# Holding back x4 and the rows of x until the third pair of slabs has landed, with 18 products in the first clock fill and 6 in the fill at the gate

### Which function is being tuned?

```python
h = rms_norm(x, pre_norm)
u, g_ssm, xc, bc, cc, g_conv, r_ssm, r_conv = split(h @ w_in)
y = s5_ssm(u, ...)                       # a scan over all earlier positions
y = gelu(y); y = y * sigmoid(y @ w_glu + b_glu) * silu(g_ssm)
z = bc * causal_dwconv3(cc * xc) * silu(g_conv)
merged = sigmoid(r_ssm) * (y @ w_ssm_out) + sigmoid(r_conv) * (z @ w_conv_out)
x = x + rms_norm(merged @ w_o, post_norm)
e = (p @ w_ple) * sigmoid(x @ w_ple_gate)
x = x + rms_norm(e, ple_norm)
```

### What was edited?

The issue of block 4 now waits until the third part of `wu` (the third pair of slab and weight) has landed. Rows 0 and 1 of x are issued behind block 4 and no longer behind the fourth pair. The first fill has 18 products and no longer 22, the fill at the gate 6 and no longer 3.

```diff
-    WARM_UP, IN_WAIT = 22, 3
+    WARM_UP, IN_WAIT = 18, 6
...
+                if u == ("x", SLAB_BLOCKS):
+
+                    wait_raw(sp, ("wu", 2))
                 cols = half_cols(1) if n < 2 else slice(0, D)
                 sp.dma_start(slot(u)[:, cols], src[:, cols]).then_inc(raw_full[n % RAW], 16)
-                for b in {("wu", 3): (0, 1), ("x", 5): (2, 3), ("x", 7): (4, 5, 6, 7)}.get(u, ()):
+                for b in {("x", 4): (0, 1), ("x", 5): (2, 3), ("x", 7): (4, 5, 6, 7)}.get(u, ()):
                     rows_in(b)
```

### What did one profiled run look like?

The page is one execution under the profiler, slowest core; times in us unless marked ns, Lnnn a source line. Parts: engine busy times, 40 slices in busy tenths (PEclk is TensorE's granted clock), DMA queues, the critical chain, the costliest instruction groups (busy, mean ns, idle before and its releaser), DMA issues.

```text
span 220.4 us, 3799 instructions; the slowest of 8 cores (219.0 to 220.4 us)
## 1 busy us (share of the span) xinstructions
PE 209.2 (95%) x1428; PEld 175.8 (80%) x1428; DVE 186.1 (84%) x464; ACT 90.4 (41%) x153; POOL 1.8 (1%) x8
## 2 busy tenths in 40 slices
PE   8999998999999999999999999999999999979970
PEld 8988886888999997444549998999998888766860
DVE  0668999999995999999999999617579999989955
ACT  2557487800838413001010100224369764867440
POOL 1000000100000000000000000000000000000000
PEclk9999999999999999999999999999999999996997
DMA  5999999999999489899989999999999999960002
GB/s 131 327 294 313 323 331 339 340 326 335 328 300 274 157 221 260 274 259 311 295 241 260 266 278 280 258 280 399 303 326 344 333 333 331 320 242 12 3 0 95
DMA packets 16866, 58.63 MB, mean 266 GB/s; under 512 B 1872, under 2 KB 2256, under 8 KB 16848
## 3 DMA queue, kind: packets, MB, share of 16 engines
q1 hardware_dynamic: 16704, 58.13, 84.4%
q10 hardware_dynamic: 144, 0.26, 0.4%
HBM read 57.86 MB, written 0.52 MB: 265 GB/s over the span
## 4 chain that ended last, share of the span: by engine, by line
PE 46%; DVE 38%; DMA 7%; issue 3%; ACT 2%; SPq 2%; DVEq 0%; ACTq 0%
PE banks L1305 18%; PE banks L1277 8%; PE banks L1278 8%; PE banks L1279 8%; DMA raw<-in_w_units 7%; DVE rot L1041 5%; DVE rot L705 5%; DVE tree L705 4%; DVE ring_lo L705 2%; SPq L433 2%; PE banks L1376 2%; PE banks L1392 1%; DVE s_i L1061 1%; DVE rot L1029 1%; DVE tree L961 1%
## 5 line engine op out<-in xcount | busy, mean ns | idle before, releaser
L1305 PEld LDWEIGHTS banks<-hx,raw 128*128 128x128 f32 x576 | 65.0, 191 | 1.1 <-issue 0.9
L1305 PE MATMUL banks<-hx,raw 128*128 128x128 f32 (+1 forms) x576 | 65.7, 275 | 0.0
L705 DVE TENSOR_TENSOR ring_lo<-raw,ring_hi 128x1024 fp32r<-128x1024 f32 (+1 forms) x41 | 45.1, 1129 | 7.1 <-ACT ring_hi L486 6.6
L486 ACT ACTIVATE ring_hi<-raw 128x1024 fp32r<-128x1024 f32 (+1 forms) x41 | 38.4, 976 | 7.8 <-DMA raw<-in_x_slabs 3.8
L1317 PE MATMUL banks<-raw,hx 128*128 128x512 f32 x64 | 28.3, 597 | 0.0
L1317 PEld LDWEIGHTS banks<-raw,hx 128*128 128x128 f32 x64 | 11.9, 190 | 14.3 <-issue 14.1
L542 ACT ACTIVATE gelu_part<-gelu_part 128x128 f32<-128x128 f32 x4 | 1.2, 309 | 35.0 <-DVE gelu_part L1097 35.0
L1277 PE MATMUL banks<-wu_hi,ring_hi 128*128 128x512 f32 x32 | 12.6, 393 | 0.8 <-DVE ring_lo L705 0.8
L1278 PE MATMUL banks<-wu_lo,ring_hi 128*128 128x512 f32 x32 | 12.5, 390 | 0.0
L1279 PE MATMUL banks<-wu_hi,ring_lo 128*128 128x512 f32 x32 | 12.5, 389 | 0.0
L1041 DVE TENSOR_TENSOR_SCAN rot<-small,rot 128x128 f32<-128x128 f32 x32 | 12.4, 458 | 0.0
(11 more groups left out here) (189 smaller groups left out, 362.4 us busy)
## 6 DMA issues: line engine op xcount, KB each, us to landing
raw<-in_w_units SPq DMA_DIRECT2D x87, 512.0 KB, 9.6
rows_x<-in_x_rows SPq DMA_DIRECT2D x8, 512.0 KB, 18.4
raw<-in_x_blocks SPq DMA_DIRECT2D x4, 512.0 KB, 19.9
raw<-in_x_slabs SPq DMA_DIRECT2D x3, 512.0 KB, 12.5
hx<-in_x_ext SPq DMA_DIRECT2D x1, 520.0 KB, 21.7
b_c<-in_b_blk SPq DMA_DIRECT2D x1, 512.0 KB, 8.2
post_row<-in_post_norm SPq DMA_DIRECT2D x1, 512.0 KB, 7.8
ple_row<-in_ple_norm SPq DMA_DIRECT2D x1, 512.0 KB, 8.8
```

The source lines that it names most:

```text
L486: S.activation(hi[:, cols], raw_piece(piece), ACT.Copy).then_inc(hi_done, 1)
L705: return V.tensor_tensor(o, a, b, op)
L1305: last = M.matmul(o[:, cols], w[:, at_k:at_k + P], moving(k), start=(k == 0), stop=(k == k_count - 1))
```

### How long did it take before?

| | before |
|---|---|
| time, median of 3 runs | 221.57 us (221.41 to 221.71) |
| the profiled execution's own time | 222.19 us |
| its span on the slowest core | 220.4 us |
| PE (TensorE) busy | 209.2 us, 95% |
| DVE (VectorE) busy | 186.1 us, 84% |
| ACT (ScalarE) busy | 90.4 us, 41% |
| DMA, mean over the span | 266 GB/s |
| chain that ended last | PE 46%, DVE 38%, DMA 7%, issue 3%, ACT 2%, SPq 2% |
| granted clock of PE, 199.6 to 203.8 us | 0.59 (1.00 in every stretch read before it) |

### What was expected?

TensorE was taken to set the pace up to the scan, then VectorE's scan, then TensorE again. From 221.57 us, 1.6 us for start and wait and 0.1 us for the gate gave 219.9 us, range 218.8 to 221.3.

### Did it help?

The kernel needs nearly the same time, 0.26% less.

The changed kernel takes 221.09 us (median of 10 runs) against 221.57 us before; the ratio is 0.9974, with a 95% interval of 0.9964 to 0.9983. It is faster by 0.26%, some 0.5 us, and not by the 1.7 us that were forecast; the time lies inside the range of 218.8 to 221.3 us that was given with the forecast. Executions in which the cores of one die were disturbed count in the medians and are left out of the ratios.

A forecast was written before the change was run, and what follows sets the result against it.

The forecast's parts named there:

- bounded by VectorE at about 1.6 us: Up to the scan: saved start and old wait, 0.95 + 0.8 = 1.75 us, of which VectorE lets about 1.6 us through.
- The start: First fill: four products fewer free 1.35 us, of which about 0.95 us can be used before the first slab product.
- The price of a product: First fill: each product dropped was taken to save 7.45 / 22 = 0.34 us.
- The old wait of 0.8 us: On the way to the scan: TensorE's only wait, 0.8 us for block 5's remainder, was to come home.
- The last part of `wu`: Transfers before the scan: its landing, starting ScalarE at 19.97 us, some 3 us sooner; VectorE about 1.7 us sooner.
- the gate, where TensorE multiplies ones: Three more products cost about 1 us inside idle 1.48 us; kept clock gains at most 0.5 us, counted 0.1, chance one-third.
- The way to the other side: Transfers: block 4 and first rows land too late, block 5's remainder comes a microsecond later: 222.5 us; slower 0.09.

### Why was the prediction wrong?

The direction was right and the size was not: 0.5 us were measured, about a third of the 1.7 us that were forecast. The cause of the measured 0.5 us: the start of the scan on VectorE is held by two limits that lie side by side, and the change moves both a little. One is TensorE's first slab product plus 62.55 us of work without a gap; the other is the begin of block 5's remainder (the low part that VectorE splits off before TensorE can multiply that block) plus 36.40 us. The first fill of 18 products moves only the first and alone gave a ratio of 1.0004; the order of the transfers moves only the second and alone gave 1.0003; both together, without the longer fill at the gate, gave 0.9975, and the whole change 0.9974. On the 8 cores of the two profiled executions the first limit came forward by 0.48 us and the second by 0.84 us on average, and the scan by 0.64 us. Over all eight traces the first product came 0.41 us sooner with 18 products than with 22, and the remainder 0.81 us sooner in the new order than in the old one.

The prediction had this mechanism, that a sooner start and a sooner remainder must come home together: 0.95 us from the start and 0.8 us from TensorE's wait for the remainder, bounded by VectorE at about 1.6 us. It took three sizes too large. An estimate from the limits of the 8 cores says how much each weighs: with the forecast 0.95 us and 1.7 us on every core the scan would have started 1.26 us sooner on average. So of the 1.0 us that are missing (1.6 against 0.64 us) about 0.6 us lie in the two moves, which were half as large as forecast, and the rest in a wait that most cores did not have.

- The start, forecast 0.95 us sooner: it came 0.48 us sooner on average over the cores (8.03 to 7.55 us). The price of a product was wrong. It was the fill's length over its 22 products, 0.34 us, but in the fill TensorE's rate rises. With windows of 1 us on the kernel before, core 5, its instructions of the fill were (columns: length, PE, PEld, granted clock, DMA share, GB/s):

```profile
5.00:6.00 1.00, 1.00 (x7) 1.00 (x7) 1.00 0.88 208
6.00:7.00 1.00, 1.00 (x11) 1.00 (x11) 1.00 1.00 301
```

  A product is two instructions, so by this count one that is dropped from the end saves 2/11 = 0.18 us on this core; four more made the start 0.91 us later, 0.23 us each. Then the landing of the first part binds, which the forecast took from one core (first high parts ready at 7.12 us): over the cores ScalarE's first split began at 4.45 to 6.83 us in the changed kernel, and in no trace did a first product start less than 1.38 us behind it. On the latest core of the changed kernel the fill ended at 6.65 us and TensorE waited 1.57 us for the first high parts, to 8.22 us. The Trainium skill, in "TensorE: Matmul & The Clock Gate", Part 1 ("The HAM clock gate"), says that the number of products at the slow rate varies from run to run; the traces agree in so far as the same 22 products took 6.66 to 8.07 us on the 8 cores.

- The old wait of 0.8 us, forecast to come home: it stood on the one core that the page showed, the slowest of its execution, and that execution took 222.19 us, 0.62 us above the median. Of the 8 cores one other waited there, 0.5 us, one 0.2 us, and for five the list of waits has none. The prediction had both times before it and took the row as typical.

- The last part of `wu`, forecast some 3 us sooner, and VectorE with it 1.7 us: ScalarE's first split of that part came 0.55 us sooner on average (18.38 to 17.83 us), and block 5's remainder 0.84 us (34.22 to 33.38 us). Here too the row was that of the latest core: on the 8 cores of before the split began at 17.29 to 19.97 us. That VectorE follows this landing was right, and it passes it on whole: on 13 of the 16 cores of the two traces block 4's remainder begins 7.17 to 7.22 us behind that split. Of the 0.84 us, 0.63 us are there when block 4's remainder begins (25.69 to 25.06 us). The other 0.21 us lies between the two remainders; there VectorE waits for the squares of rows 0 and 1, 0.69 us on core 3 of before. The spacing of the two remainders is 8.19 to 8.22 us on 7 of the 8 cores of the changed kernel and 8.20 to 9.00 us before, so this wait shrank; it was not tried apart.

Right was the gate, where TensorE multiplies ones while VectorE works out what it needs next. Three products more ended inside the idle time (0.81 us of 1.48 us is left), the clock stayed at 1.00, and where it had dropped before, 2 of 8 cores, the stretch from the scan to the last additions shrank by 0.4 us, inside the 0.5 us to which the prediction had bounded that gain by VectorE's six splits. In the time it cannot be seen: the longer fill at the gate alone measured 1.0009 (0.9970 to 1.0048), and the change without it 0.9975.

The way to the other side, that holding block 4 back would let it land too late, did not come: ScalarE's split of block 4 began at 20.45 us on average and no longer at 24.06 us.

### What carries over to other kernels?

The time of several cores is that of the slowest in each execution, so a wait on the page's core is worth its length only if the other cores have it: read the limit on every core, and compare the profiled execution's own time with the median first. Where two engines' limits on the same point lie as close as here (70.58 and 70.62 us on average), an edit that moves one measures as nothing, and the pair has to be tried together before either is thrown away. Price what is dropped from the end of a run of instructions by the rate at its end, and ask what binds next.

### What did the runs show of the hardware that was not expected?

The profile's granted clock reads 1.00 all through the first fill, although TensorE's instructions of it come 7 in a us and then 11; the rate changed at about 6 us on core 5 of the kernel before, and the granted clock did not show it. The landing of the same first transfer, 300 KB, let the first split start anywhere from 4.45 to 6.83 us on the cores of one execution; with the first fill of 18 this spread, not the fill, sets the start of 3 to 4 of the 8 cores. The same idle time kept the clock on one core and lost it on another: 1.48 us behind a fill of 3 products at the gate lost it on 12 of 40 cores, and each loss cost 0.2 to 0.4 us there.
